# A two-block transformer kernel: the transposes of a normalised tile one to three pieces later, and a bias add moved into the loop of the reciprocal roots

## The diff under test

Two edits, both to the order of work only. In chunk 0 of a projection with four token tiles (only in1 comes here with tiles still to be turned), the transposes of tile tt + 1 go ahead of the last of tile tt's four pieces instead of ahead of the first; projections with two tiles stay as they were. On GpSimd, the two loops of the layer norm become one: reciprocal root of tile 0, bias add of tile 0, reciprocal root of tile 1, bias add of tile 1, instead of both roots and then both adds.

```diff
@@ -782,7 +782,7 @@
                         normed_first = ph in ("in1", "gin", "din")
                         for tt in tts:
                             for p in pieces:
-                                if p == pieces[0 if len(tts) == 4 else -1] and normed_first and tt + 1 in tts and (ph, tt + 1) not in turned:
+                                if p == pieces[-1] and normed_first and tt + 1 in tts and (ph, tt + 1) not in turned:
                                     norm_turns(ph, tt + 1)
                                 if tt == tts[0]:
                                     weights(p)
@@ -1653,7 +1653,6 @@
             for tt in X_TILES:
                 pool.wait_ge(*stats.seen(("aggr", tt)))
                 power(sm(LN_RS + tt), sm(LN_MV + 2 * tt + 1), 1, 1.0, LN_EPS, rstd, ("ln", tt))
-            for tt in X_TILES:
                 pool.wait_ge(*ln_v.seen((tt, "gain")))
                 pool.tensor_tensor(gv[:, tt, :], gv[:, tt, :], ln_gb[:, 1, :], ALU.add).then_inc(*ln_p.at(tt))
```

## The computation

```python
# first block, layer l
h = rms_norm(x, norm_g[l]) * (1 + sc[:, None]) + sh[:, None]
hc = rms_norm(ctx, norm_g[l]) * (1 + sc_c) + sh_c
qa, ka, va, ga, qb, kb, vb, gb, qn, kn, vn, gn = split_proj(h @ w_in[l])
qa_c, ka_c, va_c, ... = split_proj(hc @ w_in[l])

# second block, gated MLP
def layer_norm(x, gain, bias):
    mu = jnp.mean(xf, axis=-1, keepdims=True)
    var = jnp.mean(jnp.square(xf - mu), axis=-1, keepdims=True)
    y = (xf - mu) * lax.rsqrt(var + LN_EPS)
    return (y * gain + bias).astype(x.dtype)

def gmlp_mixer(h, w_in, ln_g, ln_b, w_s, b_s, w_out):
    proj = h @ w_in
    uv = jax.nn.gelu(proj[..., : 2 * GMLP_WIDTH], approximate=False)
    z = proj[..., 2 * GMLP_WIDTH:]
    u, v = uv[..., :GMLP_WIDTH], uv[..., GMLP_WIDTH:]
    v = layer_norm(v, ln_g, ln_b)
    ...
    return (u * sv * jax.nn.silu(z)) @ w_out
```

## Baseline

| | before |
|---|---|
| time, median of 3 runs | 1224.45 us (1223.39 to 1225.33) |
| profiled execution: its time, its span | 1224.45 us, 1222.7 us |
| PE busy (matmul) | 1127.8 us, 92% |
| DVE (VectorE), ACT (ScalarE), POOL (GpSimd) busy | 732.7, 599.1, 254.1 us |
| mean granted TensorE clock | 0.971 |
| L1499, L1501, the two POOL instructions of `power`, all shapes | 286 ns and 1328 ns mean |
| PE's share of the chain that ended last | 61% |

### One profiled run, no edit

The page is one execution under the profiler, slowest core; times in us unless marked ns, Lnnn a source line. Parts: engine busy times, 40 slices in busy tenths (PEclk is TensorE's granted clock), DMA queues, the critical chain, the costliest instruction groups (busy, mean ns, idle before and its releaser), DMA issues.

```text
span 1222.7 us, 16717 instructions
## 1 busy us (share of the span) xinstructions
PE 1127.8 (92%) x5877; PEld 899.4 (74%) x5877; DVE 732.7 (60%) x1330; ACT 599.1 (49%) x1170; POOL 254.1 (21%) x324
## 2 busy tenths in 40 slices
PE   5979999898989989999998999999799999999997
PEld 2657677676668777787776787888588887888785
DVE  3358887887763754744465577564565646455543
ACT  3334554434762445664564543454444455545552
POOL 1473330273004231301300121000122202011100
PEclk8999999998999998999999999999899999999999
DMA  8745463424122323222203856545366664444301
GB/s 332 157 156 182 128 166 115 138 74 134 36 69 68 109 72 101 71 86 70 69 18 121 281 171 189 170 159 192 100 197 185 186 189 126 134 124 131 108 2 52
DMA packets 79291, 157.94 MB, mean 129 GB/s; under 512 B 5793, under 2 KB 6089, under 8 KB 78953
## 3 DMA queue, kind: packets, MB, share of 16 engines
q1 hardware_dynamic: 75880, 147.41, 38.6%
q0 software_dynamic: 3328, 9.46, 3.4%
HBM read 153.73 MB, written 3.11 MB: 128 GB/s over the span
## 4 chain that ended last, share of the span: by engine, by line
PE 61%; DVE 7%; ACT 4%; issue 3%; POOL 2%; DMA 1%; POOLq 0%; ACTq 0%; DVEq 0%; SPq 0%
PE bank L749 14%; PE bank L751 14%; PE bank L750 14%; PE bank L898 4%; PE bank L883 3%; PE bank L974 3%; PE bank L873 2%; PE bank L947 2%; PE bank L959 2%; DVE w_lo L1692 1%; ACT w_hi L1101 1%; PE bank L769 1%; DVE work L1712 1%; POOL small L1501 1%; PE bank L730 1%
## 5 line engine op out<-in xcount | busy, mean ns | idle before, releaser
L749 PE MATMUL bank<-w_lo,h_hi 128*128 128x512 f32 (+1 forms) x1152 | 460.1, 399 | 22.7 <-DVE h_lo L1761 7.8
L751 PE MATMUL bank<-w_hi,h_hi 128*128 128x512 f32 (+1 forms) x1152 | 445.5, 387 | 0.0
L750 PE MATMUL bank<-w_hi,h_lo 128*128 128x512 f32 (+1 forms) x1152 | 445.2, 386 | 0.0
L1692 DVE TENSOR_TENSOR w_lo<-raw,w_hi 128x1024 fp32r<-128x1024 f32 x224 | 286.6, 1285 | 172.9 <-ACT w_hi L1101 171.6
L1101 ACT ACTIVATE w_hi<-raw 128x1024 fp32r<-128x1024 f32 x224 | 235.9, 1057 | 269.8 <-PE bank L751 228.4
L749 PEld LDWEIGHTS bank<-w_lo,h_hi 128*128 128x128 f32 x1152 | 221.5, 192 | 72.4 <-issue 25.0
L751 PEld LDWEIGHTS bank<-w_hi,h_hi 128*128 128x128 f32 x1152 | 220.4, 191 | 44.4
L750 PEld LDWEIGHTS bank<-w_hi,h_lo 128*128 128x128 f32 x1152 | 221.4, 192 | 38.8
L898 PE MATMUL bank<-work,stage 128*128 128x128 f32 x640 | 92.7, 286 | 0.0
L1680 POOL TENSOR_TENSOR stage<-stage 128x512 f32<-128x512 f32 x24 | 42.4, 1786 | 217.3 <-DVE stage L529 217.3
L898 PEld LDWEIGHTS bank<-work,stage 128*128 128x128 f32 x640 | 83.2, 200 | 1.2 <-issue 0.4
(11 more groups left out here) (173 smaller groups left out, 1100.5 us busy)
## 6 DMA issues: line engine op xcount, KB each, us to landing
raw<-in_b_w_in_dram SPq DMA_DIRECT2D x80, 512.0 KB, 3.7
raw<-in_w_in_dram SPq DMA_DIRECT2D x56, 512.0 KB, 4.0
raw<-in_a_w_in_dram SPq DMA_DIRECT2D x48, 512.0 KB, 3.8
raw<-in_w_ada_dram SPq DMA_DIRECT2D x32, 512.0 KB, 3.7
work<-in_w_ada_dram SPq DMA_DIRECT2D x16, 512.0 KB, 11.4
raw<-in_w_out_dram SPq DMA_DIRECT2D x16, 512.0 KB, 3.5
raw<-in_a_w_out_dram SPq DMA_DIRECT2D x16, 512.0 KB, 3.5
raw<-in_b_w_out_dram SPq DMA_DIRECT2D x8, 512.0 KB, 3.5
```

The lines of the kernel that those rows point to most:

```text
L749: pe.matmul(bank, hT(h_hi, ph, at, tt), w_lo[:, s, k, lo:lo + w], start=first, stop=False)
L750: pe.matmul(bank, hT(h_lo, ph, at, tt), w_hi[:, s, k, lo:lo + w], start=False, stop=False)
L751: mm = pe.matmul(bank, hT(h_hi, ph, at, tt), w_hi[:, s, k, lo:lo + w], start=False, stop=last)
L1692: dve.tensor_tensor(w_lo[:, i % SPLIT, :, :], raw[:, PIECE_AT[p] % RAW, :, :], w_hi[:, i % SPLIT, :, :].bitcast(F32), ALU.subtract).then_i ...
```

## Expected

The prediction took TensorE, 92% busy with an in-order queue, as the limit. It summed 4.8 + 1.5 = 6.3 us, took off a little to plus 5.9, and forecast 1230.4 us, within 1227.6 to 1232.4.

## Timing with the edit

Run time went up by 0.82%.

The changed kernel took 1234.05 us in the median (1224.38 us before); ratio 1.0082, interval 1.0059 to 1.0103. The prediction was slower by 5.9 us, 1230.4 us, so the sign was right and the size too small. Its profiled execution took 1232.61 us with a span of 1230.6 us, 7.9 us more than before. One disturbed execution, at 1317.0 us, is left out of the ratio.

What follows compares the result with a forecast made beforehand.

Steps and rivals of the forecast that it cites:

- the lost cover: In in1 chunk 0, one piece instead of four covers a tile's preparation, so tile 3's products start later: plus 4.8 us.
- tile 1, ahead of which no transposes stand any more, gain nothing: In in1 chunk 0, the time before tile 1 gains nothing, since at 427.71 it already waited for its own low part.
- The second edit: In the layer norm, VectorE's scaling of tile 1 waits behind GpSimd's bias add and ends later, delaying TensorE: plus 1.5 us.
- The sum: Whole kernel: 4.8 + 1.5 = 6.3 us at full size, cut to plus 5.9 us for what later waits absorb.
- an absorption that did not happen: After both edits, later waits absorb a little of the delay, taking 6.3 us to 5.9 us.
- The rival reading: Later waits on transfers take up most of the delay, leaving about 1225.5 us; chance 0.06 for within 0.2%.
- the second edit pays for itself by ending the collision of VectorE and GpSimd: In the layer norm, scaling tile 1 takes 1.35 us instead of 5.64 us, which pays for most of its wait.

## Afterwards

### Why the prediction had the sign and the waits right, and the size wrong

The main cause of the slowdown is that TensorE now waits in the first chunk of the second input projection. A tile's first product comes 3.97 us after its transposes begin, because ScalarE and VectorE have to scale and split the tile in between. With the transposes ahead of the last piece, one piece covers this; before, four did. Counted from the last piece of tile 0 to the first product of tile 3 it took 12.17 us before and 17.03 us after, 4.86 us more. With the transposes ahead of the third of a tile's four pieces, instead of the fourth, it was 2.79 us more. With this edit alone the kernel took 1230.48 us against 1224.29 us, ratio 1.0054 (1.0038 to 1.0070).

Point by point:

- The prediction put the lost cover at 4.8 us and had none of it come back. That was right: 4.86 us, and 4.85 us still at the second piece of the next chunk. The two narrow context tiles take only half a normal tile's time per piece, so the last piece of tile 2 hides very little of tile 3's preparation.
- It had tile 1, ahead of which no transposes stand any more, gain nothing. That was right: tile 1 waited 1.04 us for the low part of its activations, in the time that the transposes had filled before.
- The second edit, which puts the GpSimd bias add of tile 0 ahead of the reciprocal root of tile 1, was put at 1.5 us and measured 1.19 us. VectorE's scaling of the second tile waited 5.41 us for the reciprocal root and then ran in 1.35 us; before, it ran into the GpSimd add and took 5.64 us. The root was done 0.92 us after the add, sooner than the means over all shapes had led to (1 to 1.6 us). The Trainium skill, SBUF — State Buffer, "Who interferes with whom", says that such a VectorE instruction and a GpSimd one that both need the shared port pair do not share it: the later one blocks fully. The trace agrees in the main: the same instruction took 5.64 us against 1.35 us, and ended 1.09 us after the add had ended, where a block to the very end of the add would give 1.35 us.
- The sum is the step that failed: "6.3 us at full size; I take off a little for what later waits absorb, to plus 5.9". Nothing was absorbed (4.86 + 1.19 = 6.05 us of waits stayed to the end), and the sum had no term for anything but the waits, TensorE's clock among it. That 5.9 us comes so near to 6.05 us is partly luck: the second edit was put 0.3 us too high, and 0.4 us were taken off for an absorption that did not happen. The changed kernel lies 9.2 us over before in the means (1233.8 against 1224.6 us), so some 3 us are not in the waits. The range ended at 1232.4 us and missed the median of 1234.05 us.

What the 3 us are is only partly settled; most likely a part of them is TensorE's clock, lowered by the longer idle stretches. Four things speak for it.

- In the profiled execution of the changed kernel the granted clock fell to 0.57 (a mix of 1.2 and 2.4 GHz) in 749 to 753 us, right after TensorE had stood idle 1.11 and 2.50 us within ten us; 1.6 us were lost there. The Trainium skill, TensorE: Matmul & The Clock Gate, Part 1, has the array fall to half rate after idle time and come back with activity; this row shows that order.
- Matched product by product, this execution falls behind the one of the kernel before at the two edits, and otherwise only in or right behind stretches in which at least one of the two ran at the lower clock.
- From the last piece of tile 0 to the last product of the kernel, three profiles of the changed kernel took 10.05, 7.23 and 9.64 us more than before. When the waits were filled with transposes nobody reads, so that TensorE stayed busy but the work behind them came at most 0.3 us earlier, two profiles took 6.23 and 6.53 us more, close to the 6.05 us of the waits.
- The mean granted clock of all compared executions was 0.9713 after and 0.9733 before: 0.0020 x 1230 us x 2 = 4.9 us more at half clock, which costs up to half of that, 2.5 us. Among the 33 executions of the changed kernel the time rises by 0.7 us for each 0.001 that the clock falls; by that slope it is 1.4 us.

The times bear this out weakly. With the waits filled the mean fell to 1231.9 us: by 1.5 us, with a standard error of 0.8, against the twelve executions of the changed kernel timed beside them (1233.4 us, clock 0.9719 against 0.9726), and by 2.0 us, with a standard error of 0.7, against all 33. Against the clock stand three things. Filling the new waits alone gained 0.5 us only. The changed kernel once ran at a mean clock of 0.9730 and was still 8.0 us slower than the kernel before beside it, at 0.9736. And the unchanged kernel also meets such a stretch in this place in some executions. Even with the waits filled the kernel lies 7.3 us over before in the mean, so 1 to 2 us stay unexplained, and the runs do not separate it from noise.

The rival reading, that later waits on transfers take up the delay, fell: between stretches at the lower clock the two timelines run at a constant distance from the layer norm to the end, through all later transfers. So did any reading in which the second edit pays for itself by ending the collision of VectorE and GpSimd: the wait behind it ends 1.19 us later. The timing alone would not show this; with this edit alone the kernel took 1226.90 us, ratio 1.0014 (0.9999 to 1.0028).

### What to carry to other kernels

Put the transposes of the next tile so early that the products behind them outlast the whole preparation chain, and measure that chain from the transposes to the first product: here 3.97 us, against 1.4 us for a wide piece and 0.7 us for a narrow one. In an engine that works in order, do not put a long instruction (5.5 us) ahead of a short one (0.8 us) that another engine waits for, even if the long one no longer collides with that engine. When a change adds idle stretches to a TensorE that is busy 92% of the time, give the sum a term for the clock, and make the range wider on the slow side: here 6.05 us of new waits went with 9.2 us of lost time.

### What the runs showed of the hardware that was not expected

- Some stretches at half clock come in one execution and not in another of the same kernel. The kernel before, profiled twice, had one at the layer norm once (granted clock 0.57 in 740 to 744 us) and none the other time. Of four profiles with the bias add moved and no filled waits, three had one there; of four without that edit, one; of the two with filled waits, none. These are few, and one of the two with filled waits had a stretch at 0.57 elsewhere, in 427 to 431 us.
- The changed kernel also scattered more: 1228.9 to 1238.0 us, against 1221.9 to 1228.5 us for the one before, a standard deviation of 2.4 against 1.5 us. With the bias add moved alone it was 2.5 us in twelve executions, with the transposes moved alone 1.6 us in six, though the waits of the latter are four times as long.
